# Routed experts in a fixed list of 64-slot halves, with weights read once in 8 KB runs

## The diff under test

Experts are ordered by their token counts on the chip (a rank of each expert, a permutation matrix, two small matmuls). The position in that order, not the expert, has a fixed number of 64-slot halves (`HALVES`), which gives a fixed list of blocks: 65 blocks in layer 0, of them 11 shared by two experts, and 46 in layer 1, of them 19 shared. The blocks are unrolled. In a shared block the rows of two experts stand in slots 0 to 63 and 64 to 127, gate and up are one matmul of 512 columns per expert and k with the rows as the stationary operand, written to two column tiles (partitions 0 to 63 and 64 to 127), and the product is turned on PE afterwards. Behind the list runs a loop of at least one block, which takes the last expert with two halves and all slots that do not fit the list. Weights of each expert are loaded once into one of four buffers, gate and up in 8 KB runs per partition; the hidden rows are stored in a permuted column order to match. The down projection of a block now stands behind gate and up of the next one. Slots without a token are left out of the gather by a bounds check. The sums go to two DRAM tensors in one, which are both zeroed and both read back.

```diff
+HALF = P // 2
+HALVES = ((5,) + (3,) * 11 + (2,) * 42 + (1,) * 10, (3,) * 2 + (2,) * 26 + (1,) * 36)
+def last_whole(layer):
+    return max(p for p in range(N_EXP) if HALVES[layer][p] == 2)
+def block_plan(layer):
+    halves = HALVES[layer]
+    odd = [p for p in range(N_EXP) if halves[p] % 2]
+    pairs = list(zip(odd[0::2], odd[1::2]))
+    heavy, light = [], []
+    for p, q in pairs:
+        group = [((e, 2 * r), (e, 2 * r + 1)) for e in (p, q) for r in range(halves[e] // 2)] + [((p, halves[p] - 1), (q, halves[q] - 1))]
+        (heavy if len(group) > 1 else light).append(group)
+    heavy += [[((e, 2 * r), (e, 2 * r + 1)) for r in range(halves[e] // 2)] for e in range(N_EXP) if halves[e] % 2 == 0 and e != last_whole(layer)]
+    plan, n_light = [], 0
+    for i, group in enumerate(heavy):
+        plan += group
+        while n_light * len(heavy) < len(light) * (i + 1):
+            plan += light[n_light]
+            n_light += 1
+    return plan
...
+    c[:, C_COL + 3] = (r >= HALF) * (TOK + P)
...
-        y_dram = nc.dram_tensor("expert_sums", (TOK + P, D), F32).ap()
-        g["rows_sems"] = [nc.alloc_semaphore(name=n) for n in ("gathered0", "gathered1", "scattered0", "scattered1")]
+        y_dram = nc.dram_tensor("expert_sums", (2 * (TOK + P), D), F32).ap()
+        g["rows_sems"] = [nc.alloc_semaphore(name=n) for n in ("gathered0", "gathered1", "gathered2", "scattered")]
...
-                    o.then(nc.vector.scalar_tensor_tensor(h[:, i % 2, :], x[:, i, :], rs[:, i:i + 1], mul[:, s, :], ALU.mult, ALU.mult))
-                    nc.vector.tensor_tensor(h[:, i % 2, :], h[:, i % 2, :], add[:, s, :], ALU.add).then_inc(h_ready, 1)
+                    if kind == 0:
+                        o.then(nc.vector.scalar_tensor_tensor(h[:, i % 2, :], x[:, i, :], rs[:, i:i + 1], mul[:, s, :], ALU.mult, ALU.mult))
+                        nc.vector.tensor_tensor(h[:, i % 2, :], h[:, i % 2, :], add[:, s, :], ALU.add).then_inc(h_ready, 1)
+                    else:
+                        o.then(nc.vector.scalar_tensor_tensor(sq[:, :], x[:, i, :], rs[:, i:i + 1], mul[:, s, :], ALU.mult, ALU.mult))
+                        o.then(nc.vector.tensor_tensor(h[:, i % 2, :].rearrange("p (k j) -> p j k", k=KT), sq[:, :].rearrange("p (j k) -> p j k", k=KT),
+                                                       add[:, s, :].rearrange("p (j k) -> p j k", k=KT), ALU.add))
+                        dve.sem_inc(h_ready, 1)
...
+                for j in range(2):
+                    for i in [*range(tiles), NT]:
+                        at = j * (TOK + P) + i * P
+                        sp.dma_start(y_dram[at:at + P, :], zero[:, :]).then_inc(zeroed, 16)
+                sp.wait_ge(listed_early, 1)
+                for j in range(2):
+                    load_gate_up(sp, A, layer, r, first_uses(layer)[j], r["w_gu"][j], ahead)
+                    load_down(sp, A, layer, r, first_uses(layer)[j], r["w_down"][j], ahead)
+                sp.wait_ge(zeroed, 2 * 16 * (tiles + 1))
...
+                o.then(v.tensor_copy(tally[0:E, :], ps_c[0:E, E:E + 1]))
+                o(v.tensor_copy(indices[:, :], cst[0:E, C_COL + 1:C_COL + 2].broadcast_to([E, P])))
+                o(v.tensor_copy(tallies[:, :], tally[0:E, 0:1].broadcast_to([E, P])))
+                o(v.tensor_scalar(above[0:E, :], ps_c[0:E, 0:E], tally[0:E, :], None, ALU.is_gt))
+                o.then(v.tensor_scalar(one_of[0:E, :], ps_c[0:E, 0:E], tally[0:E, :], None, ALU.is_equal))
+                o.then(v.tensor_tensor(one_of[0:E, :], one_of[0:E, :], cst[0:E, C_TRI:C_TRI + E], ALU.mult))
+                o.then(v.tensor_tensor(above[0:E, :], above[0:E, :], one_of[0:E, :], ALU.add))
+                o.then(v.tensor_reduce(place[0:E, :], above[0:E, :], AX.X, ALU.add))
+                o.then(v.tensor_scalar(perm[0:E, :], cst[0:E, C_IOTA:C_IOTA + E], place[0:E, :], None, ALU.is_equal))
+                dve.sem_inc(placed, 1)
...
+def first_uses(layer):
+    order = []
+    for block in block_plan(layer):
+        for pos, _ in block:
+            if pos not in order:
+                order.append(pos)
+    return order + [last_whole(layer)]
+def expert_at(eng, r, at):
+    return eng.value_load(r["expert"][0:1, at:at + 1], min_val=0, max_val=N_EXP - 1)
+def load_gate_up(sp, A, layer, r, pos, w, sem):
+    e = expert_at(sp, r, pos)
+    for m, n in enumerate(("exp_w_gate", "exp_w_up")):
+        sp.dma_start(w[:, m, :, :], A[n][layer:layer + 1, bass.ds(e, 1)].rearrange("a e (p k) n -> p (a e k) n", p=P)).then_inc(sem, 16)
+def load_down(sp, A, layer, r, pos, w, sem):
+    e = expert_at(sp, r, pos)
+    sp.dma_start(w[:, :, :], A["exp_w_down"][layer:layer + 1, bass.ds(e, 1)].rearrange("a e (k p) n -> p (a e k) n", p=P)).then_inc(sem, 16)
...
+    PLAN = block_plan(layer)
+    ORDER = first_uses(layer)
+    NB, SEEK, NW = len(PLAN), 3, 4
+    PLAN.append(((last_whole(layer), 0), (last_whole(layer), 1)))
+    NF = NB + 1
+    W_MORE = (N_EXP - 1) % NW
+    shared = [pos[0] != pos[1] for pos in ([half[0] for half in block] for block in PLAN)]
+    load_of = [[ORDER.index(pos) for pos in dict.fromkeys(half[0] for half in block)] for block in PLAN]
+    last_use = [max(b for b in range(NF) if n in load_of[b]) for n in range(N_EXP)]
+    turned_hid = [sum(shared[:b + 1]) for b in range(NF)]
...
             def _(sp):
+                for n in range(2, N_EXP - 1):
+                    if n >= NW:
+                        sp.wait_ge(gu_done, last_use[n - NW] + 1)
+                    load_gate_up(sp, A, layer, r, ORDER[n], w_gu[n % NW], gu_in[n % NW])
+                    if n >= NW:
+                        sp.wait_ge(y_done, last_use[n - NW] + 1)
+                    load_down(sp, A, layer, r, ORDER[n], w_down[n % NW], dn_in[n % NW])
+                sp.wait_ge(gu_done, last_use[N_EXP - 1 - NW] + 1)
+                sp.wait_ge(y_done, last_use[N_EXP - 1 - NW] + 1)
+                sp.sem_inc(more_done, 1)
+                with sp.Fori(0, count(sp), 1) as b:
+                    sp.wait_ge(more_done, b + 1)
+                    e = more_expert(sp, b)
+                    for m, n in enumerate(("exp_w_gate", "exp_w_up")):
+                        sp.dma_start(w_gu[W_MORE][:, m, :, :], A[n][layer:layer + 1, bass.ds(e, 1)].rearrange("a e (p k) n -> p (a e k) n", p=P)
+                                     ).then_inc(more_w, 16)
+                    sp.dma_start(w_down[W_MORE][:, :, :], A["exp_w_down"][layer:layer + 1, bass.ds(e, 1)].rearrange("a e (k p) n -> p (a e k) n", p=P)
+                                 ).then_inc(more_w, 16)
...
             def _(pool):
+                def scatter(b):
                     pool.wait_ge(res_done, b + 1)
+                    if b:
+                        pool.wait_ge(scattered, 16 * b)
                     pool.sem_inc(taken, 1)
+                    pool.indirect_dma_start(out=y_dram[:, :], out_offset=bass.IndirectOffsetOnAxis(ap=at_out[:, b, :], axis=0),
+                                            in_=res[:, b % 2, :], in_offset=None, compute_op=ALU.add).then_inc(scattered, 16)
+                nc.gpsimd.memset(rows[:, :, :], 0.0).then_inc(cleared, 1)
+                pool.wait_ge(cleared, 1)
+                for b in range(SEEK):
+                    gather(b)
+                for b in range(NB):
+                    if b + SEEK < NF:
+                        gather(b + SEEK)
+                    if b >= 1:
+                        scatter(b - 1)
+                scatter(NB - 1)
...
             def _(pe):
+                def gate_up(b):
                     pe.wait_ge(rowsT_done, b + 1)
+                    if b:
+                        pe.wait_ge(hid_done, b)
+                    for n in load_of[b]:
+                        weights_here(gu_in, n, 32)
+                    if shared[b]:
                         for k in range(KT):
+                            for h, n in enumerate(load_of[b]):
+                                last = nc.tensor.matmul(ps_g[h * HALF:(h + 1) * HALF, 0:2 * HID], rowsT[:, k * P + h * HALF:k * P + (h + 1) * HALF],
+                                                        w_gu[n % NW][:, :, k, :], start=(k == 0), stop=(k == KT - 1))
+                        pe.sem_inc(g_done, 1)
+                    else:
+                        w = w_gu[load_of[b][0] % NW]
+                        for m in range(4):
+                            for k in range(KT):
+                                last = nc.tensor.matmul((ps_g, ps_up)[m // 2][:, m % 2 * P:(m % 2 + 1) * P], w[:, m // 2, k, m % 2 * P:(m % 2 + 1) * P],
+                                                        rowsT[:, k * P:(k + 1) * P], start=(k == 0), stop=(k == KT - 1))
+                            if m == 1:
+                                last.then_inc(g_done, 1)
                     last.then_inc(gu_done, 1)
+                def turn_hidden(b):
                     pe.wait_ge(hid_done, b + 1)
+                    if turned_hid[b] > 1:
```

(88 more changed lines are left out.)

363 lines of the change are left out of this document (222 added, 141 removed).

## The computation

```python
def routed_experts(h, idx, w, w_gate, w_up, w_down):
    ...
    def run_block(args):
        tok, wt, e = args
        xb = h[tok]
        hid = jax.nn.silu(xb @ w_gate[e]) * (xb @ w_up[e])
        return (hid @ w_down[e]) * wt[:, None]
    y = lax.map(run_block, (slot_tok.reshape(n_blocks, MOE_BLOCK), slot_w.reshape(n_blocks, MOE_BLOCK), block_e))
    return jax.ops.segment_sum(y.reshape(n_slots, d), slot_tok, num_segments=t)

def moe_ffn(h, router_w, router_bias, w_gate, w_up, w_down, sh_gate, sh_up, sh_down):
    scores = jax.nn.sigmoid(jnp.matmul(h, router_w, preferred_element_type=F32))
    ...
    _, idx = lax.top_k(jnp.where(expert_keep, sel, -jnp.inf), TOP_K)
    ...
    shared = (jax.nn.silu(h @ sh_gate) * (h @ sh_up)) @ sh_down
    return routed_experts(h, idx, w, w_gate, w_up, w_down) + shared
```

## The kernel as it stood

| what | value |
|---|---|
| median of 3 runs | 3492.55 us |
| the profiled execution: its own time | 3493.81 us |
| its span in the trace | 3492.0 us |
| granted TensorE clock, mean | 0.919 |
| PE busy | 3053.6 us (87%) |
| DVE busy | 1336.0 us (38%) |
| ACT busy | 778.9 us (22%) |
| POOL busy | 595.9 us (17%) |
| expert weight loads | 3 x 144 issues of 1024 KB |
| DMA packets | 471659, 722.54 MB; under 2 KB 385678 |
| instruction queues | 0.82 MB and 0.25 MB |

### Profiler output for the unedited kernel

The page is one execution under the profiler, slowest core; times in us unless marked ns, Lnnn a source line. Parts: engine busy times, 40 slices in busy tenths (PEclk is TensorE's granted clock), DMA queues, the critical chain, the costliest instruction groups (busy, mean ns, idle before and its releaser), DMA issues. The chain is left out here.

```text
span 3492.0 us, 49608 instructions
## 1 busy us (share of the span) xinstructions
PE 3053.6 (87%) x17786; PEld 2235.0 (64%) x17787; DVE 1336.0 (38%) x3240; ACT 778.9 (22%) x1179; POOL 595.9 (17%) x410
## 2 busy tenths in 40 slices
PE   4799996678989999999999599975778999999996
PEld 0468553344667778777787358544446777777774
DVE  0377447733332222222222457448333222222222
ACT  0204452211012222222222214442111222222221
POOL 0004003400012222222222004005001222222221
PEclk8899897878899999999999699986778999999998
DMA  8211003511469999999999411000144999999997
GB/s 343 53 52 37 0 1 119 175 49 42 154 194 342 345 345 344 343 341 345 345 345 344 121 61 49 1 4 0 49 172 156 345 345 344 342 344 345 345 345 249
DMA packets 471659, 722.54 MB, mean 207 GB/s; under 512 B 39054, under 2 KB 385678, under 8 KB 470426
## 3 DMA queue, kind: packets, MB, share of 16 engines
q1 hardware_dynamic: 429530, 568.36, 46.7%
q0 software_dynamic: 42048, 153.11, 16.8%
HBM read 632.29 MB, written 89.13 MB: 207 GB/s over the span
## 5 line engine op out<-in xcount | busy, mean ns | idle before, releaser
L1965 PEld LDWEIGHTS ex_ps_g<-ex_rowsT,moe_w_gu 128*128 128x128 f32 x4608 | 530.2, 193 | 149.1 <-issue 85.0
L1965 PE MATMUL ex_ps_g<-ex_rowsT,moe_w_gu 128*128 128x128 f32 x4608 | 553.9, 279 | 36.2 <-DMA moe_w_gu<-in_exp_w_up 28.5
L1965 PE MATMUL ex_ps_up<-ex_rowsT,moe_w_gu 128*128 128x128 f32 x4608 | 538.1, 275 | 0.0
L1980 PE MATMUL ex_ps_y<-moe_w_down,ex_hid 128*128 128x512 f32 x1152 | 529.8, 603 | 0.0
L1965 PEld LDWEIGHTS ex_ps_up<-ex_rowsT,moe_w_gu 128*128 128x128 f32 x4608 | 526.1, 192 | 0.0
L1980 PEld LDWEIGHTS ex_ps_y<-moe_w_down,ex_hid 128*128 128x128 f32 x1152 | 207.1, 190 | 206.7 <-issue 206.6
L1830 POOL DMA_INDIRECT ex_rows<-h_rows,ex_at_in x148 | 145.0, 980 | 1131.6 <-DVE ex_at_in L1884 1119.8
L1844 POOL DMA_INDIRECT expert_sums<-ex_res,ex_at_out x144 | 228.5, 1587 | 452.2 <-ACT ex_res L1930 431.2
L1920 ACT ACTIVATE ex_rowsT<-ex_ps_x 128x1024 f32<-128x1024 f32 x146 | 149.5, 1024 | 655.7 <-PE ex_ps_x L1953 655.7
L1869 DVE TENSOR_SCALAR ex_hot<-cst,moe_first,moe_rank 128x128 bf16<-128x128 f32 x752 | 206.7, 347 | 125.1 <-issue 123.5
L1930 ACT ACTIVATE ex_res<-ex_ps_y,ex_wt 128x1024 f32<-128x1024 f32 x144 | 160.5, 1115 | 378.3 <-PE ex_ps_y L1980 378.3
(11 more groups left out here) (305 smaller groups left out, 3072.4 us busy)
## 6 DMA issues: line engine op xcount, KB each, us to landing
moe_w_gu<-in_exp_w_gate SPq DMA_DIRECT2D x144, 1024.0 KB, 11.3
moe_w_gu<-in_exp_w_up SPq DMA_DIRECT2D x144, 1024.0 KB, 16.1
moe_w_down<-in_exp_w_down SPq DMA_DIRECT2D x144, 1024.0 KB, 14.9
w_mod_t<-in_w_mod SPq DMA_DIRECT2D x8, 3072.0 KB, 17.8
rec_w_mod<-in_w_mod SPq DMA_DIRECT2D x48, 512.0 KB, 4.5
w_in_t<-in_w_in SPq DMA_DIRECT2D x22, 1024.0 KB, 5.2
w_out_t<-in_w_out SPq DMA_DIRECT2D x4, 2048.0 KB, 11.4
expert_sums<-rt_zero SPq DMA_DIRECT2D x12, 512.0 KB, 11.5
```

Of the source, the lines that this page charges most:

```text
L1965: last = nc.tensor.matmul((ps_g, ps_up)[m // 2][:, m % 2 * P:(m % 2 + 1) * P], wgu[:, a, k, m * P:(m + 1) * P], rowsT[:, a, k * P:(k + 1) ...
L1980: last = nc.tensor.matmul(ps_y[:, h * BANK:(h + 1) * BANK], hid[:, m * P:(m + 1) * P], wd[:, a, m, h * BANK:(h + 1) * BANK], start=(m == 0 ...
```

## A guess before measuring

The expert stretches were taken as bound by PE, with DMA engines full at 338 GB/s; 3492 - 159 - 180 - 15 + 77 = 3215, called 3220 us, range 3130 to 3340 us.

## On the chip

Change in run time: -5.4%.

The changed kernel takes 3300.84 us (median of 4 runs, 3295.41 to 3304.86) beside 3491.28 us for the kernel before (4 runs, 3483.35 to 3493.34). The ratio is 0.9457, with a 95% interval of 0.9437 to 0.9478: 5.4% faster.

The account below looks back on a forecast made before the run.

Parts of the forecast that it names:

- Layer 0 stays bound by PE and saves 13 blocks of 12.2 us: Layer 0's expert blocks: the list cuts 78 to 65 while PE remains the limit, saving 159 us.
- A shared block costs as much as a whole one, because two column tiles run side by side: Blocks shared by two experts: overlapping matmuls should make each cost about 12.5 us, like a whole one.
- tiles that do not overlap: Shared blocks: 30 of them would cost up to 10 us more each, time near 3440 us, still faster; no separate chance.
- Layer 1 becomes bound by DMA, at an estimated 400 GB/s, and saves 180 us: Layer 1's experts: 243 MB take 608 us by DMA against 561 us by PE, where blocks took 805 us.
- Whole blocks lose their waits for weights, 15 us: Blocks of one expert: no more PE waits for weights, saving another 15 us or so.
- Overheads of 77 us: Serial extra block about 20 us a layer, later first weight loads 10 us a layer, second sum tensor and strided norm 17 us.
- the mechanism that was forecast: Before each layer's experts: the first weight loads now wait for the ordering of experts, 10 us a layer.
- Instruction fetches as the way to end slower: Unrolled code: 111 blocks each stalling 3 us on fetches behind full DMA engines, about 3550 us; slower overall had chance 0.06.

## Review

### Why the prediction was right, and where it was 81 us off

The main cause of the measured 190 us is the number of blocks, and with it the number of times that weights are read: 144 blocks of up to 128 slots became 113 (65 and 46 of the list, and one of the loop in each layer), and 432 loads of 1 MB became 384. The change without the long runs, that is with gate and up read in 1 KB runs again, took 3372.5 us, 120 us less than the kernel before in the same job (3492.9 us). That it was the number of blocks, and not waits saved by reading less, is worked out and not from a run of its own: PE's waits for weights in the kernel before were 28.5 us in all, while PE was busy 3053.6 us before and 2746.3 us with the list and 1 KB runs. The 8 KB runs gave 71 us more on top of the list, and next to nothing without it: the kernel before with these runs alone took 3488.3 us (ratio 0.9984, 0.9969 to 0.9999). The two parts need each other. With 144 blocks PE has no gap to give back; with fewer blocks the DMA engines come to the fore, and then their rate is time.

**Layer 0 stays bound by PE and saves 13 blocks of 12.2 us: right.** The 65 blocks took 795 us, 12.23 us each. With the serial block behind the list (20 us), the forecast was 139 us less for layer 0's experts, and the traces show 136.5 us less. The layer is close to its other limit, though: with gate and up in 1 KB runs again it took 36 us more.

**A shared block costs as much as a whole one, because two column tiles run side by side: right.** Gate and up of a shared block took 7.09 us on PE at the full clock, those of a whole block in the kernel before 7.4 us, and down took 3.65 us beside 3.68 us. With the matmuls of one tile all ahead of those of the other they took 12.29 us, and the kernel 3440.9 us, 140 us more. The prediction's rival, tiles that do not overlap, was put near 3440 us. That the number came out the same is chance: the rival stood on a base of 3220 us, and in this run only gate and up were slowed. The forecast leaned on a row with four column tiles, 0.19 us a record; with two tiles it was 7.09 / 32 = 0.22 us. The speedup for the pair is 12.29 / 7.09 = 1.73. The Trainium skill, TensorE: Matmul & The Clock Gate, section Part 3: Packing small matmuls — row/col tiling, gives a measured speedup of 2.38 for three tiles of 32 columns; the same order of gain, on another shape.

**Layer 1 becomes bound by DMA, at an estimated 400 GB/s, and saves 180 us: right in kind, wrong in the rate.** This is the step that failed. The layer's 46 blocks took 672 us and not 608. The estimate lay between the 338 GB/s of the kernel before and the 433 GB/s of plain 24 KB runs, and took the run length to be what holds the rate down. It also took the rate to hold from end to end. The middle of layer 1 moved 365 GB/s, the whole of it 342 GB/s, which is 230 MB in 672 us; about 13 MB of the forecast's 243 MB had been loaded ahead. At 365 GB/s throughout, 230 MB would take 630 us. The other 42 us lie at the ends: the queue stood for 41.7 us at the start, and the first 61 us moved only 10 MB.

Four runs say what held the middle. Down in 8 KB runs in place of 4 KB changed nothing (3297.1 us, 368 GB/s), so 4 KB runs for a third of the weights were not the limit. Issuing gate and up of the next expert ahead of down of this one raised the rate to 378 GB/s and saved 36 us in all (3264.5 us), 23 of them in layer 1. These loads had stood in the queue behind the wait that frees the down buffer. That wait lasted up to 18.8 us in layer 1, where in the kernel before it lasted 3.2 us at most; that the new order of down behind the next gate and up made it longer is likely but was not tried. Without the reload of 60 of the 64 down matrices of each layer, layer 1's blocks took 587 us and the kernel 3197.8 us, so the bytes in flight cost time too. But with the two column tiles one after the other, layer 1 had its DMA engines at a share of 0.87 and PE still waited 80 us for weights, so bytes are not the whole of it. A shared block needs the weights of two experts at once, out of four buffers; no run had more buffers, and how the loss divides stays open. What holds the mixed traffic of weights, gathered rows and accumulated sums at 378 GB/s where plain loads reach 433 was not tried either. The Trainium skill, DMA: Bandwidth & Descriptors, section Specifications, gives about 358 GB/s as the limit from HBM for one core, half of what a stack gives to two. By that figure, as an estimate, 243 MB would take 679 us. Here, with one core at work, the stretch at 378 GB/s and the first stage's 433 GB/s lie above it, so the measurements decide against it as a ceiling. That 679 is near the measured 672 us is chance, since only 230 MB moved in that time.

**Whole blocks lose their waits for weights, 15 us: did not come.** At 12.23 us a block was no shorter than the 12.2 us before. In layer 0 the waits for weights went from 14.6 us in 35 places to 11 us in five, three of them in shared blocks.

**Overheads of 77 us: somewhat more.** The serial block behind each list was put at 20 us, and in layer 0 that is what it added: from the last matmul of the list to the combine's first load it was 29.8 us, where before it was 10.0 us. In layer 1, up to the combine's last load, it was 25 us more. The other stages grew by 47.9 us (17.8 + 25.6 + 4.5) against 37 expected. The strided store makes up 7 us (1.92 in place of 1.22 us, ten times) and the additional sum in the combine 12 us (1.22 us, ten times). The remaining 29 us lie mostly with the routing, but not by the mechanism that was forecast. Layer 0's first expert weights were asked for at 971.0 us, where before it was 883.2 us, and yet nothing waited for them: the first gate matmul waited 1.1 us, for its turned rows. Much of it is DVE's work ahead of the first block: in layer 0, PE's wait in the shared expert's down projection, behind the ordering on DVE, was 8.4 us in place of 2.1 us, and its waits for the search of the first blocks' tokens were 12.7 us in place of 8.4 us.

**Instruction fetches as the way to end slower: did not happen.** The unrolled lists raised the instruction queues from 0.82 and 0.25 MB to 2.00 and 0.52 MB, and layer 0, with 65 unrolled blocks and the DMA engines at a share of 0.99 in its middle, kept 12.23 us a block. The stall of 3 us a block that this rival supposed does not show.

So the forecast saving of 277 us met a traced one of 198 us. Of the 79 us between them, 45 us are layer 1's blocks, 15 us waits that did not go, 11 us the stages around the experts, 5 us the serial block of layer 1 and 3 us layer 0's blocks. The profiled executions lie 8 us further apart than the medians, and the sum of 3215 us had been called 3220 us, which gives the 81 us. The range held because its sum had large terms of the right kind; its one estimated rate was too high.

### What to carry to other kernels

Before pricing a change that relieves one limit, write down how far away the next one is: here PE and the DMA engines stood within a few per cent of each other, so the long runs were worth about 5 us alone (at most 11) and about 71 us once there were fewer blocks. Take a DMA rate from a row with the same mix of traffic, and look at the order in which loads and the waits that free their buffers stand in one queue, at the start of a stretch above all. Two small matmuls in two column tiles cost about the time of one if they alternate in the queue, so small experts can share a block, at the price that two sets of weights must be there at once.

### What the runs showed of the hardware that was not expected

**The clock falls after a wait of 5 us.** In the changed kernel's layer 1, PE had been busy without a gap at the full clock (2978 to 2983 us, 1.00). Then it waited for weights from 2983.5 to 2988.7 us, where the granted clock was 0.77, and the first 4.3 us of the shared block behind it ran at 0.50, the level of 1.2 GHz. The rows are busy time by stretch ahead of the wait, in it, at the block's start and in its later part: the stretch and its length, then busy us of PE, the weight loads, DVE, ACT and POOL, the granted clock, the DMA share and GB/s.

```profile
2978.00:2983.00 5.00, 5.00 (x37) 2.81 (x35) 2.23 (x10) 1.02 (x1) 1.06 (x1) 1.00 1.06 320
...
2983.50:2988.70 5.20, 0.00 (x0) 0.01 (x1) 0.00 (x0) 1.10 (x1) 1.58 (x1) 0.77 1.00 392
2988.70:2993.00 4.30, 4.28 (x10) 1.37 (x12) 0.00 (x0) 0.00 (x0) 0.00 (x0) 0.50 1.04 330
2993.50:2998.00 4.50, 4.50 (x23) 1.48 (x20) 0.00 (x0) 0.00 (x0) 0.00 (x0) 1.00 1.02 370
```

At 0.50 a pair of records, one of each tile, started 0.85 us after the last (2989.60 and 2990.45 us); at 1.00, the level of 2.4 GHz, it was 0.43 us (2993.95 and 2994.38 us). So this wait cost PE more than its own length. The mean clock of layer 1's blocks was 0.92 with these waits, and 0.99 in the run without the down loads; PE was busy 584 us in the one and 555 us in the other for the same matmuls.

**PE looks past a few queued matmuls of one tile to start those of the other.** Each fp32 matmul shows as two records. With four records (two matmuls) of one tile ahead in the queue the first records of the two tiles still started 0.02 us apart (3007.41 and 3007.43 us, in the run that queued one tile behind the other). With 16 records (eight matmuls) ahead the overlap was mostly gone: 32 records took 12.29 us, of 32 x 0.43 = 13.8 us if none had overlapped. Depths between these were not tried. The Trainium skill, TensorE: Matmul & The Clock Gate, section The mechanism (in Part 3), says that matmuls start and end strictly in program order. In this run they did not, if the queue keeps the order in which the kernel was written: the second tile's first record started ahead of the first tile's second.

**The same DMA share can stand for different rates.** A share of 1.06 went with 344 GB/s in the kernel before, and 1.02 with 365 and with 378 GB/s in two kernels that move the same bytes in the same runs and differ only in when the loads are issued.
